# Rope's sine products swapped by DMA, and new places for small jobs in the orders of three engines

**Profiler page.** One profiled execution on the slowest core, in us unless ns is written; L12 is line 12 of the kernel. 1 busy time (PEld: TensorE's weight loads), 2 busy tenths in 40 slices (PEclk: granted clock), 3 DMA queues, 4 the chain that ended last, 5 costly groups with the idle time before them and its releaser, 6 DMA issues. The chain is left out here.

```text
span 1191.9 us, 18500 instructions
## 1 busy us (share of the span) xinstructions
PE 1127.2 (95%) x7012; PEld 1004.3 (84%) x7012; DVE 818.2 (69%) x1333; ACT 507.3 (43%) x950; POOL 169.9 (14%) x118
## 2 busy tenths in 40 slices
PE   6999997999999999999999999798999999999996
PEld 5899996888896666699999999788899757769996
DVE  5886576667888876662487755857787887666135
ACT  4734332434366543451364333333334845445122
POOL 2004222111100000002120322312110000000211
PEclk9999998999999999999999999899999999999998
DMA  9632231112064442382142132211104361106003
GB/s 345 239 95 76 76 100 32 52 36 59 9 229 159 142 150 81 112 287 80 41 150 56 47 118 82 76 52 36 49 20 134 133 219 54 45 16 249 1 27 133
DMA packets 71210, 122.02 MB, mean 102 GB/s; under 512 B 4561, under 2 KB 59985, under 8 KB 68049
## 3 DMA queue, kind: packets, MB, share of 16 engines
q1 hardware_dynamic: 71120, 120.83, 30.4%
HBM read 98.62 MB, written 16.42 MB: 97 GB/s over the span
## 5 line engine op out<-in xcount | busy, mean ns | idle before, releaser
L1217 PE MATMUL psum<-h_hi,unit_hi 128*128 128x384 f32 x576 | 202.6, 352 | 1.6 <-issue 1.6
L1217 PE MATMUL psum<-h_hi,unit_lo 128*128 128x384 f32 x576 | 197.4, 343 | 0.0
L1217 PE MATMUL psum<-h_lo,unit_hi 128*128 128x384 f32 x576 | 194.8, 343 | 0.0
L1081 PE MATMUL psum<-h_hi,w_hi 128*128 128x384 f32 x528 | 179.0, 339 | 2.7 <-DVE x L2397 1.7
L1081 PE MATMUL psum<-h_hi,w_lo 128*128 128x384 f32 x528 | 176.7, 335 | 0.0
L1081 PE MATMUL psum<-h_lo,w_hi 128*128 128x384 f32 x528 | 176.7, 335 | 0.0
L1217 PEld LDWEIGHTS psum<-h_hi,unit_hi 128*128 128x128 f32 x576 | 112.2, 195 | 4.9 <-issue 4.6
L1217 PEld LDWEIGHTS psum<-h_hi,unit_lo 128*128 128x128 f32 x576 | 112.1, 195 | 0.0
L1217 PEld LDWEIGHTS psum<-h_lo,unit_hi 128*128 128x128 f32 x576 | 111.5, 194 | 0.0
L922 POOL TENSOR_TENSOR unit_sum<-raw 128x512 f32<-128x512 f32 x36 | 52.5, 1457 | 392.8 <-PE psum L1217 316.1
L1081 PEld LDWEIGHTS psum<-h_hi,w_hi 128*128 128x128 f32 x528 | 99.1, 188 | 6.2 <-issue 4.2
(11 more groups left out here) (296 smaller groups left out, 2268.7 us busy)
## 6 DMA issues: line engine op xcount, KB each, us to landing
raw<-in_w_in SPq DMA_DIRECT2D x18, 1024.0 KB, 5.6
raw<-in_w_mod SPq DMA_DIRECT2D x15, 1024.0 KB, 5.2
first_mod<-in_w_mod_first SPq DMA_DIRECT2D x8, 1024.0 KB, 15.3
raw<-in_w_out SPq DMA_DIRECT2D x10, 768.0 KB, 5.7
tab<-in_c_rope SPq DMA_DIRECT2D x6, 1152.0 KB, 7.6
x<-in_xT SPq DMA_DIRECT2D x3, 1536.0 KB, 9.5
gate_scratch<-mg SPq DMA_DIRECT2D x4, 1152.0 KB, 4.4
mix<-gate_scratch SPq DMA_DIRECT2D x2, 2304.0 KB, 10.4
```

What stands on the lines that cost most here:

```text
L1081: mm = pe.matmul(psum[:, bank, 0:BLK], w_[:, k, :], h[:, k, blk(n)], start=(k == 0 and i == 0), stop=(k == KD - 1 and i == 2))
L1217: mm = pe.matmul(psum[:, bank, 0:BLK], w_[:, k, :], h[:, k, :], start=(start and k == 0 and i == 0), stop=(stop and k == 3 and i == 2))
```

**Starting point.**

| | us |
|---|---|
| median of 3 runs | 1198.74 (1198.49 to 1198.75) |
| the profiled execution's own time | 1193.73 |
| its span | 1191.9 |
| TensorE busy in the span | 1127.2 (95%) |
| VectorE busy | 818.2 (69%) |
| ScalarE busy | 507.3 (43%) |
| GpSimd busy | 169.9 (14%) |
| stage 160 to 210 (SK_SV, then the start of S_G, layer 0): TensorE busy / granted clock | 41.79 / 0.90 |
| stage 735 to 790 (the same, layer 1): TensorE busy / granted clock | 46.80 / 0.91 |
| stage 210 to 375 (local tiles, layer 0): TensorE busy / granted clock | 154.98 / 0.98 |
| stage 790 to 925 (local tiles, layer 1): TensorE busy / granted clock | 125.78 / 0.97 |
| median of one 128x384 matmul of the nine pairs | 0.334 |

**Computes.**

```python
z = h @ w_in                                   # (1152, 1024) @ (1024, 2752)
(cv_h, cv_b, cv_c, cv_g, m_q, m_kv, m_kr, m_g, s_q, s_k, s_v, s_g) = split(z)
ckv = rmsnorm(m_kv, kv_norm_g)                 # latents
cq  = rmsnorm(m_q, q_norm_g)                   # latent queries
krope = rope(m_kr, pos, MLA_THETA)
q = rope(s_q, pos, SWA_THETA)                  # 4 heads x 64
k = rope(s_k, pos, SWA_THETA)                  # 2 heads x 64
o_swa = sink_attention(q, k, s_v, sink, 2-chunk band)   # local attention, tiles t = 0..8
out_swa = o_swa * silu(s_g)

def rope(x, pos, theta):                       # halves of 32
    ...
    return concatenate([x1 * cos - x2 * sin, x1 * sin + x2 * cos], axis=-1)
```

**Modification.** The rope of S_Q's two chunks and of the keys in SK_SV no longer copies the chunk. VectorE multiplies PSUM by the cosine into the chunk's place and PSUM by the sine into `mix[:, 7, :]`, the DMAs swap the halves of the sine products into `rot`, and one subtraction finishes. VectorE's work on the three ropes, their takes, the sample queries' norm (`query_norm`), the local softmax (`local_normalise`) and the local gates take new places in its order. On TensorE the latents' turns, the values' turns, the sample queries' spread and several local turns and weighings take new places; ScalarE copies values and local tiles in other places, and GpSimd adds the latent squares after a weight sum instead of before it.

```diff
...
                     for a, b in QUADS:
-                        sp.dma_start(rot[a:a + 32, :], rope_rows(c)[b:b + 32, :]).then_inc(halves_in.sem, 16)
+                        src = mix[b:b + 32, 7, :] if ROPED.index(c) else krT[b:b + 32, :]
+                        sp.dma_start(rot[a:a + 32, :], src).then_inc(halves_in.sem, 16)
 
...
                     weight_sum(p, T4)
+                    if p + 1 < len(PAIRS):
+                        weight_sum(p + 1, T3)
                     if p == WHOLE:
...
                         pool.tensor_tensor(mix[:, 1, :], mix[:, 1, :], mix[:, 7, :], ALU.add).then_inc(lat_acc.sem, 1)
-                    if p + 1 < len(PAIRS):
-                        weight_sum(p + 1, T3)
                     if p == SK_SV:
...
                     pe.wait_ge(lat_rstd.sem, lat_rstd.at(lane.layer, 2))
-                    pe.wait_ge(lat_c.sem, lat_c.at(lane.layer, 2))
+                    pe.wait_ge(svt_c.sem, svt_c.at(lane.layer, 3))
                     pe.matmul(psum[:, 7, 0:P], rstdl[:, 1, ST:TILES].broadcast_to([P, P]), ident[:], start=True, stop=True)\
...
                         pe.wait_ge(z_dve.sem, z_dve.at(lane.layer, 2 * SK_SV + 2))
-                        pe.wait_ge(q_ok.sem, q_ok.at(lane.layer, 1))
+                        pe.wait_ge(lat_c.sem, lat_c.at(lane.layer, 2))
                     for i in range(4 if n < 2 else 1):
...
                         squares_turn(1)
-                    elif after == "P3":
+                    elif after == "B12":
                         turn_latents(0)
                         turn_latents(1)
-                    elif after == "B12":
-                        turn_latents(2)
-                        sample_query_spread()
 
...
                         pe.wait_ge(lat_c.sem, lat_c.at(lane.layer, 3))
-                        pe.wait_ge(svt_c.sem, svt_c.at(lane.layer, 3))
+                        pe.wait_ge(q_ok.sem, q_ok.at(lane.layer, 1))
                     if t == ST:
...
                     def then(after):
-                        if t == 0 and after in ("B11", "block 2", "B21"):
-                            turn_values(("B11", "block 2", "B21").index(after))
+                        if t == 0 and after == "T3":
+                            turn_latents(2)
+                        elif t == 0 and after in ("P1", "B11", "block 2"):
+                            turn_values(("P1", "B11", "block 2").index(after))
+                        elif t == 0 and after == "B21":
+                            sample_query_spread()
                         elif t == 0 and after == "T2":
                             local_scores(0)
-                        elif after == ("T4" if t else "B22"):
+                        elif after == ("B22" if t == 0 else "T1" if t == ST else "T4"):
                             local_turn(t)
-                        elif t and after == ("P1" if t > 2 else "B11"):
+                        elif t and after == ("B11" if t > 2 else "block 2"):
                             local_turn(t - 1)
-                        elif t and after == "block 2":
+                        elif t and after == ("block 2" if t > 2 else "B21"):
                             local_weigh(t - 1)
                             local_scores(t)
-                        elif after == "P3":
+                        elif after == "P3" and t < ST:
                             local_weigh(t)
-                            if t < ST:
-                                local_scores(t + 1)
-                            else:
-                                turned(0)
-                        elif after == "B12" and t == ST:
-                            turned(1)
-                            turned(2)
+                            local_scores(t + 1)
+                        elif t == ST and after == "T4":
+                            local_weigh(ST)
+                        elif t == ST and after in ("B22", "P3", "B12"):
+                            turned(("B22", "P3", "B12").index(after))
                     return then
...
                     first_product(p)
+                    if p == S_G:
+                        values_copy(0)
+                    unit_split(p, T2)
+                    if p == S_G:
+                        values_copy(1)
+                    if t >= 4:
+                        local_copy(t - 1)
                     if p == CV_C + 1:
                         conv_tap_0(1)
-                    if t >= 4:
-                        local_copy(t - 1)
-                    unit_split(p, T2)
+                    unit_split(p, T1)
+                    if p == S_G:
+                        values_copy(2)
+                    if p == SK_SV:
+                        latent_copies(0)
+                    unit_split(p, T4)
                     if t == 2:
                         local_copy(1)
-                    unit_split(p, T1)
-                    if p == SK_SV:
-                        latent_copies(0)
-                    elif p == S_G:
-                        values_copy(0)
-                    unit_split(p, T4)
-                    if p == S_G:
-                        values_copy(1)
-                    elif t >= 2:
+                    if t >= 2:
                         local_exps(t)
...
                     if p == S_G:
-                        values_copy(2)
                         local_exps(0)
...
                         latent_copies(2)
+                    if t >= 0:
+                        local_copy(t)
                     if t == ST:
                         query_parts()
-                    if t >= 0:
-                        local_copy(t)
                     unit_split(p + 1, T3)
...
                     elif pair in (SK_SV, S_Q):
+                        n = ROPED.index(c)
                         dve.wait_ge(mg_out[pair == SK_SV].sem, mg_out[pair == SK_SV].at(lane.layer, 16))
-                        cp(b3(rope_rows(c)), z, sig=z_dve)
+                        dve.wait_ge(tab_in.sem, tab_in.at(lane.layer, 16))
+                        dve.wait_ge(lat_acc.sem, lat_acc.at(lane.layer, 1))
+                        dve.wait_ge(halves_in.sem, halves_in.at(lane.layer, 64 * n))
+                        tt(b3(rope_rows(c)), z, b3(tab[:, 0, :]), ALU.mult)
+                        tt(b3(mix[:, 7, :]), z, b3(tab[:, 1, :]), ALU.mult, sig=z_dve)
                     elif pair == S_G:
...
                         out, n = rope_rows(c), ROPED.index(c)
-                        dve.wait_ge(tab_in.sem, tab_in.at(lane.layer, 16 if n else 0))
                         dve.wait_ge(halves_in.sem, halves_in.at(lane.layer, 64 * (n + 1)))
-                        tt(out, out, tab[:, 0, :], ALU.mult)
-                        tt(rot[:], rot[:], tab[:, 1, :], ALU.mult)
-                        tt(out, out, rot[:], ALU.add, sig=roped)
+                        if n == 0:
+                            dve.wait_ge(tab_in.sem, tab_in.at(lane.layer, 0))
+                            tt(out, out, tab[:, 0, :], ALU.mult)
+                            tt(rot[:], rot[:], tab[:, 1, :], ALU.mult)
+                        tt(out, out, rot[:], ALU.subtract if n else ALU.add, sig=roped)
                     elif pair == CV_G:
...
                     t = 2 * (p - S_G)
-                    if t >= 2:
-                        local_normalise(t - 1)
                     if p == CV_B + 1:
                         conv_tap(1, 2)
+                    if p == S_Q + 1:
+                        work(2 * S_Q)
                     if p > WHOLE:
                         take(2 * p - 1)
-                        if p == SK_SV + 1:
-                            work(2 * SK_SV)
-                            query_norm()
                         if p == S_G + 1:
...
                         conv_tap(0, 1)
+                    if p == SK_SV + 1:
+                        work(2 * SK_SV)
                     unit_rest(p, T2)
-                    if p == S_Q + 1:
-                        work(2 * S_Q)
                     unit_rest(p, T1)
                     unit_rest(p, T4)
+                    if p == S_Q + 1:
+                        work(2 * S_Q + 1)
+                    if p == SK_SV + 1:
+                        query_norm()
                     if t >= 2:
...
                         conv_tap(0, 2)
-                    if t >= 2:
+                    if t > 2:
                         local_normalise(t)
...
                     unit_rest(p, B22)
+                    if t == 2:
+                        local_normalise(t)
                     if t == 0:
...
                     whole_1(p)
-                    if p == S_Q + 1:
-                        work(2 * S_Q + 1)
                     if t == ST:
+                        local_gate(t)
                         query_parts()
+                    if p != SK_SV:
+                        unit_rest(p + 1, T3)
                     take(2 * p)
-                    unit_rest(p + 1, T3)
                     if p == SK_SV:
```

(9 more changed lines are left out.)

**Outcome.** New time over old: 0.9619, so faster.

| | before | after |
|---|---|---|
| median of 4 runs, us | 1198.62 (1198.42 to 1198.75) | 1152.97 (1152.44 to 1153.41) |
| ratio, with 95% interval | | 0.9619 [0.9602, 0.9636] |
| the profiled execution's own time / its span | 1193.73 / 1191.9 | 1153.41 / 1151.6 |
| mean granted clock of TensorE | 0.980 | 0.994 |

The change takes 45.65 us off the median, 3.8%. The two traced executions differ by 40.3 us; the other 5.3 us lie between the timed runs and the traced one, mostly in the kernel before (4.9 us).

What follows compares the result with a forecast made beforehand. TensorE was taken as the bound, waiting on VectorE. Waits removed at the latents', values' and local turns plus clock recoveries, less new waits, were summed to about 33 us, so 1166 us, range 1157 to 1179.

Steps and rivals of the forecast that it cites:

- the waits at the latents' turns: TensorE waiting for VectorE where the latents are turned, 10.6 us over two layers; all but 1 us was to go.
- before the values' turns: TensorE's wait for VectorE ahead of turning the values, 5.9 us over two layers; all of it was to go.
- at the local turns: TensorE's waits for VectorE at the local tiles, 12.2 and 4.8 us over two layers; some 12 of 17.0 was to go.
- new waits: Waits the change itself would bring, place not given; about 2 us taken off the gain.
- the price of the clock: Slow matmuls after long waits: about 1.3 us for each of four recoveries, about 5; 1 to 2 at the local turns.
- freeing these turns from the query norm: The values' turns would no longer wait for the query norm; the 5.9 us before them was to go.
- The feared way to the other side: Swapped sine products land behind a 1 MB load, stalling VectorE in SK_SV 13 us a layer: about 1204 us; slower, 0.04.
- The margin: Before the query means in SK_SV, VectorE 5.4 us less, latents' turns about 2 us later; together over the 5.3 us wait.

**Why the prediction was right in its direction and too small in its size.**

The main cause is that TensorE no longer waits for VectorE in two stages of each layer (while the latents and values are turned, and while the odd local tiles are): 25.3 us of waits, and 13.2 us more because TensorE's clock no longer falls to half behind them. Together that is 38.5 of the 40.3 us by which the two traced executions differ. Of the 45.65 us of the medians, 5.3 are outside the traces.

- **The place and the direction were right.** The prediction took TensorE as the bound and named the waits at the latents' turns (10.6 us), before the values' turns (5.9) and at the local turns (17.0). All were shortened or went.
- **The waits were sized about right, in part by luck.** The forecast took 9.6 us off the latents' turns, 5.9 before the values' turns and 12 at the local turns, less 2 for new waits: 25.5. The traces show 10.6, 5.9 and 11.5, less 4.2 for new waits (for split weights): 23.8. A wait of 1.5 us for ScalarE at the query weights, which the forecast didn't count, went as well and makes it 25.3.
- **The failed step is the price of the clock.** The prediction estimated about 1.3 us for each of four recoveries behind the long waits, about 5 in all, and 1 to 2 at the local turns. The traces leave 13.2 beside the waits; TensorE's busy time, as a second way to it, fell by 7.6 us in the stage of the long waits and by 5.8 in that of the local turns. With the waits of the kernel before filled with useless products, and nothing else changed, the clock stayed at 1.00 and the stages became 11.85 us shorter. The estimate counted the slow 128x384 matmuls behind two waits a layer, but not the turns themselves, which ran slowly too (1.94 us for eight after the wait, 1.29 in the changed kernel); and it put too little at the local turns, where two of four waits of 2.04 to 2.38 us in each layer were followed by half clock as well, at about 1.5 us each.
- **The clock, as the rows show it.** TensorE was idle 5.30 us, and the granted clock of the next 4.70 us was 0.50, the lower of its two levels, 1.2 GHz of 2.4; after a 2.92 us wait it was 0.53 over 3.65 us. The Trainium skill, page "TensorE: Matmul & The Clock Gate", section "What's actually happening", says that "the default state is throttled, and activity releases the throttle"; the traces agree, for the same stretch stays at 1.00 when useless products take the place of the idle time.
- **The range was too narrow on its low side.** Waits and clock at their traced size give 1198.6 - 25.3 - 13.2 - 1.8, 1158.3 us, just inside 1157 to 1179 (1.8 being what the traces gain outside the stages). Most of the rest is that the sum was taken from the median, while its rows came from an execution 4.9 us shorter. The terms as written also add up to about 32 us, not 33. The kernel before took 1192.7 to 1198.5 us over 7 later runs; the changed one 1152.4 to 1153.4 over 4. What made the 1198 us runs long isn't traced, so that part of the gain stays open. Two things vary in the traces at hand: the kernel's first 162 us (161.4 to 166.0 us), and how many of the local turns' waits are followed by half clock (4 to 7 of 8).
- **Rope or places.** The prediction counted on both without dividing the gain. Against 1194.0 us for the kernel before, the new rope alone, all orders old, gained 14.8 us (by the traces 7.9 a layer in the first stage, where the latents and values are turned, and nothing in the local one); the new places alone gained 26.4 (5.7 a layer in the first stage, 7.3 in the local one). The sum is 41.2, near the 40.3 by which the traces of the whole change differ: the local stage belongs to the places, and the first stage is shared. The 5.9 us before the values' turns went with either part alone, so freeing these turns from the query norm, as the prediction had it, was one way to it and not the only one. With the local tiles alone put back, the changed kernel took 1170.7 us, and the local stage lost all its gain.
- **What was missed between them.** With the old rope in the new places TensorE waits 4.2 us a layer at the turn of the query squares, since three rope passes now stand ahead of the mean that it needs (ended at 177.1, against 171.8 with one pass). The saved passes are worth more where the new order puts them than where they were.
- **The feared way to the other side** was VectorE stalling for the swapped products behind a 1 MB load, by 13 us a layer. It does stall, 2.42 and 1.38 us in layer 0, and TensorE is held up there by no more than 0.25 us, between its first four and last four latents' turns.
- **The margin was thinner than forecast.** Against the 5.3 us wait at the latents' turns the prediction set about 5.4 us less work for VectorE and turns about 2 us later on TensorE, so 2 us to spare. In the changed kernel the mean that the first turns wait for is done at about 180.15 us and TensorE issues its last product before them at 180.12: the wait is gone with hardly anything to spare. VectorE's 1.38 us stall, which this sum didn't hold, lies ahead of that mean.

**What to carry to other kernels.**

A wait of the engine that sets the pace is priced with the clock behind it: read the granted clock of the few microseconds after each long wait, turns and small products included, and add what is lost there; here it came to 13.2 us on top of 25.3 us of waits. Filling such a wait with useless products is a cheap test of that price. When a pass is saved on another engine, look at which result the pace-setter waits for next and put the shortened work ahead of that result, and give a forecast the spread of the kernel that it starts from.

**What the runs showed that was not expected.**

- Waits of the same length are not always followed by half clock: of eight waits of 2.0 to 2.4 us at the local turns, 4 were in the kernel before, 5 with the new rope alone and 7 with the local tiles back in their old places, at about 1.5 us each. None of the changed kernel's waits in the local stage, up to 1.3 us, was; what decides for the longer ones, the runs don't show.
- Adding useless matmuls to TensorE, the bound engine, made the kernel 9.3 us faster.
- The same pass of 128x1152 between SBUF tensors took 1.36 us in one place and 2.30 us in another (the last rope pass of the second query chunk and of the first, in the kernel after), and 2.33 us for the second chunk with the old rope in the new places; products that read one operand from PSUM took 1.36 us. The cause wasn't tried.
